# Who splits the output projection's weights, and when its second part opens, in a two-layer hybrid decoder trunk

## The edit

1. The high parts of the output units go from GpSimd to ScalarE, one in each of the attention steps 1 to 8; GpSimd keeps their low parts.
2. The low parts of the last two chunks of the input projection (four units per layer) go from VectorE to GpSimd.
3. For the first four output columns, TensorE makes the products of k-tiles 6 and 7 before it transposes the last group's heads, and keeps these four banks open; k-tiles 4 and 5 are added later.
4. ScalarE's table for Sqrt is loaded in the step after the last unit's scores instead of after the loop.

```diff
+OPENED = 4
 # plan_banks
+            if tr == groups(l)[-1]:
+                for d in range(OPENED):
+                    add(("mix", l, d))
...
-        for d in range(KT):
+        for d in range(OPENED, KT):
             add(("mix", l, d))
 # TensorE
-                def out_products(key, ks):
-
-                    o = open_job(key)
+                def out_products(key, ks, first=True, last=True):
+
+                    o = open_job(key) if first else ps[bank_of[key][0]]
...
-                    close(ins, key)
+                    if last:
+                        close(ins, key)
...
+                    if tr == groups(l)[-1]:
+                        for j in range(2):
+                            drained(pe, ("pool", l, j))
+                        for d in range(OPENED):
+                            out_products(("mix", l, d), LATE_K[:2], last=False)
                     if tr:
                         transpose_heads(l, tr)
...
-                for j in range(2):
-                    drained(pe, ("pool", l, j))
                 for d in range(KT):
-                    out_products(("mix", l, d), LATE_K)
+                    if d < OPENED:
+                        out_products(("mix", l, d), LATE_K[2:], first=False)
+                    else:
+                        out_products(("mix", l, d), LATE_K)
 # ScalarE
+                    if n == len(units(l)):
+
+                        load_table(ACT.Sqrt)
...
+                    if n in range(1, 2 * SLOTS + 1):
+
+                        m = OUT_UNITS[l][n - 1]
+                        act.wait_ge(ring_full[(m // 2) % TRUNK_RING], 16 * (m // 2 // TRUNK_RING + 1))
+                        nc.scalar.copy(out_unit(l, n - 1)[0], trunk_weights(m)).then_inc(unit_rounded, 1)
...
-                load_table(ACT.Sqrt)
-
 # VectorE
-                    if name in CHUNK_ENDS[:-2]:
+                    if name in CHUNK_ENDS[:-4]:
                         for q in range(2):
                             split_unit(2 * (CHUNK_NO["in", l, 0] + CHUNK_ENDS.index(name) + 2) + q)
 # GpSimd
-                    pool.wait_ge(ring_full[(n // 2) % TRUNK_RING], 16 * (n // 2 // TRUNK_RING + 1))
                     hi, lo = out_unit(l, i)
-                    G.tensor_copy(hi, trunk_weights(n)).then_inc(unit_rounded, 1)
                     pool.wait_ge(unit_rounded, n + 1)
...
+                for n in range(2 * CHUNK_NO["in", l, IN_CHUNKS - 2], 2 * CHUNK_NO["in", l, IN_CHUNKS - 1] + 2):
+
+                    pool.wait_ge(unit_split, n)
+                    split_unit(n)
```

More of the change, by code:

```diff
@@ L973, in out_products @@
                         cols = slice(d * P, (d + 1) * P)
-                        pe.matmul(o[:, t0:T], w_h[:, cols], mix_hi[:, k, t0:T], start=k == ks[0], stop=False)
+                        pe.matmul(o[:, t0:T], w_h[:, cols], mix_hi[:, k, t0:T], start=first and k == ks[0],
+                                  stop=False)
                         pe.matmul(o[:, t0:T], w_l[:, cols], mix_hi[:, k, t0:T], start=False, stop=False)
                         ins = pe.matmul(o[:, t0:T], w_h[:, cols], mix_lo[:, k, t0:T], start=False,
-                                        stop=k == ks[-1])
+                                        stop=last and k == ks[-1])
                         if d == KT - 1 and k != ks[-1]:
                             ins.then_inc(unit_read, 1)
-                    close(ins, key)
+                    if last:
+                        close(ins, key)
                 for n, s, c, o, v, fin, tr in unit_steps(l):
```

## The program it belongs to

```python
for l in range(2):
    h = rmsnorm(h_res, g_mix[l])
    z = h @ w_in[l]                      # 1024 -> 1792 columns
    qa, ka, va, qb, kb, vb, uc = split(z)
    o_a = sliding_window_attention(norm(qa), norm(ka), va, sinks[l], table_a)   # 8 heads
    o_b = diff_attention(norm(qb), norm(kb), vb, table_b, lam, ...)             # 4 heads
    o_c = multiscale_pool(uc, w_pool[l], pool_scale[l])                         # 256 channels
    mix = concatenate([o_a, o_b, o_c])   # 512 + 256 + 256 = 1024
    h_res = h_res + mix @ w_out[l]
    h = rmsnorm(h_res, g_ffn[l])
    h_res = h_res + (swiglu(h, ...) if l == 0 else top2_of_8_experts(h, ...))
```

## Baseline

| | |
|---|---|
| time, median of 3 (lowest, highest) | 1516.91 us (1515.41, 1517.14) |
| profiled execution: its own time, its span | 1515.77 us, 1514.1 us |
| busy: TensorE, VectorE, ScalarE, GpSimd | 95%, 79%, 66%, 7% of the span |
| mean granted TensorE clock | 0.98 of full speed |
| layer 0: attention steps, then late output part | about 83 to 152 us, then to about 167 us |
| layer 1: attention steps, then late output part | about 443 to 490 us |

### Profiler output for the unedited kernel

One profiled execution on the slowest core, in us unless ns is written; L12 is line 12 of the kernel. 1 busy time (PEld: TensorE's weight loads), 2 busy tenths in 40 slices (PEclk: granted clock), 3 DMA queues, 4 the chain that ended last, 5 costly groups with the idle time before them and its releaser, 6 DMA issues.

```text
span 1514.1 us, 22806 instructions
## 1 busy us (share of the span) xinstructions
PE 1432.5 (95%) x7750; PEld 1230.9 (81%) x7750; DVE 1191.7 (79%) x1493; ACT 1001.6 (66%) x1331; POOL 104.7 (7%) x115
## 2 busy tenths in 40 slices
PE   6888899999888899999999999999999999999994
PEld 5878799999877788888878878878878878887883
DVE  5857555544768589988989888989889998898984
ACT  4445444443544387787777778777878778878773
POOL 0180000000135010000000000000000000000001
PEclk8999899999999999999999999999999999999998
DMA  9700496455320599999999999999999999999942
GB/s 322 196 1 1 174 376 215 153 182 169 120 75 1 189 401 393 393 397 393 393 395 394 377 357 395 361 362 394 378 351 389 374 365 377 380 373 366 387 161 98
DMA packets 207320, 438.27 MB, mean 289 GB/s; under 512 B 7000, under 2 KB 55300, under 8 KB 207256
## 3 DMA queue, kind: packets, MB, share of 16 engines
q1 hardware_dynamic: 200400, 412.18, 75.3%
q0 software_dynamic: 6304, 23.78, 4.5%
q10 hardware_dynamic: 552, 1.47, 0.3%
HBM read 420.54 MB, written 16.87 MB: 289 GB/s over the span
## 4 chain that ended last, share of the span: by engine, by line
PE 64%; DVE 3%; issue 3%; ACT 1%; DMA 0%; POOL 0%; POOLq 0%; DVEq 0%; ACTq 0%
PE bank L1149 14%; PE bank L1147 13%; PE bank L1148 13%; PE bank L1174 6%; PE bank L1176 6%; PE bank L1175 6%; PE bank L1159 1%; ACT w_hi L1409 1%; DVE te_lo L1777 0%; PE bank L1115 0%; PE bank L924 0%; PE bank L974 0%; DMA ring<-y_scratch,row_u 0%; PE bank L976 0%; PE bank L975 0%
## 5 line engine op out<-in xcount | busy, mean ns | idle before, releaser
L1738 DVE TENSOR_TENSOR w_lo<-ring,w_hi 128x1024 fp32r<-128x1024 f32 x672 | 799.1, 1222 | 97.2 <-ACT w_hi L1409 81.7
L1409 ACT CAST w_hi<-ring 128x1024 fp32r<-128x1024 f32 x672 | 699.6, 1053 | 172.6 <-PE bank L1149 94.5
L1147 PE MATMUL bank<-w_hi,te_hi 128*128 128x512 f32 x896 | 353.9, 395 | 1.4 <-issue 1.4
L1149 PE MATMUL bank<-w_hi,te_lo 128*128 128x512 f32 x896 | 350.3, 391 | 0.0
L1148 PE MATMUL bank<-w_lo,te_hi 128*128 128x512 f32 x896 | 349.4, 390 | 0.0
L1149 PEld LDWEIGHTS bank<-w_hi,te_lo 128*128 128x128 f32 x896 | 168.2, 188 | 35.8
L1147 PEld LDWEIGHTS bank<-w_hi,te_hi 128*128 128x128 f32 x896 | 168.4, 188 | 35.4 <-issue 1.6
L1148 PEld LDWEIGHTS bank<-w_lo,te_hi 128*128 128x128 f32 x896 | 168.5, 188 | 34.1
L1502 DVE TENSOR_TENSOR t_lo<-ring,t_hi 128x1024 fp32r<-128x1024 f32 (+1 forms) x95 | 112.4, 1200 | 98.3 <-ACT t_hi L1240 98.3
L1174 PE MATMUL bank<-w_hi,hid_hi 128*128 128x512 f32 x448 | 179.3, 400 | 2.3 <-DVE hid_lo L1834 2.3
L1176 PE MATMUL bank<-w_hi,hid_lo 128*128 128x512 f32 x448 | 177.1, 395 | 0.0
(11 more groups left out here) (219 smaller groups left out, 1784.0 us busy)
## 6 DMA issues: line engine op xcount, KB each, us to landing
ring<-in_w_exp_gate SPq DMA_DIRECT2D x112, 1024.0 KB, 7.6
ring<-in_w_exp_up SPq DMA_DIRECT2D x112, 1024.0 KB, 8.0
ring<-in_w_exp_down SPq DMA_DIRECT2D x112, 1024.0 KB, 7.6
ring<-in_w_in SPq DMA_DIRECT2D x14, 1024.0 KB, 8.4
ring<-in_w_ffn_gate SPq DMA_DIRECT2D x11, 1024.0 KB, 11.7
ring<-in_w_ffn_up SPq DMA_DIRECT2D x11, 1024.0 KB, 10.9
x_scratch<-work POOLq DMA_DIRECT2D x2, 4352.0 KB, 27.5
ring<-in_w_out SPq DMA_DIRECT2D x8, 1024.0 KB, 5.3
```

Source lines behind the costliest of these rows:

```text
L1147: pe.matmul(o[:, :], te_hi[:, k, :], hi[:, cols], start=k == 0, stop=False)
L1149: ins = pe.matmul(o[:, :], te_lo[:, k, :], hi[:, cols], start=False, stop=k == KT - 1)
L1409: nc.scalar.copy(w_hi[:, n % SLOTS, :], unit_weights(n)).then_inc(unit_rounded, 1)
L1738: V.tensor_tensor(w_lo[:, n % SLOTS, :], unit_weights(n), w_hi[:, n % SLOTS, :].bitcast(F32), ALU.subtract).then_inc(unit_split, 1)
```

## Timing with the edit

The edit hardly moved the run time (-0.37%).

| | before | after |
|---|---|---|
| median (lowest, highest) | 1516.6 us (1515.01, 1517.20), 6 runs | 1510.46 us (1509.91, 1511.58), 6 runs |
| profiled execution's span | 1514.1 us | 1509.0 us |
| mean granted TensorE clock | 0.980 | 0.979 |

The change made the kernel faster: ratio 0.9963, 95% interval 0.9953 to 0.9974, which is 6.1 us by the medians and 5.1 us by the two profiled spans.

A forecast was written before the change was run, and what follows sets the result against it. TensorE was taken to set the attention's pace, VectorE and ScalarE to bound the unchanged expert passes. Terms -4.6 + 5.0 - 0.5 - 3.0 - 1.0 - 0.5 = -4.6 us, with 1.2 put back -3.4: 1513.5 us, range 1508.0 to 1518.5.

The forecast's parts named there:

- The late output part: Second output part: products fill layer 0's wait, 3.0 us; less half clock there, 1.0 us; layer 1's wait, 0.5 us.
- The projections: Before the pooled columns: VectorE, freed of low parts, starts the last key normalisation sooner; 2.3 us a layer, 4.6 us gained.
- The first attention steps: Eight high parts put ScalarE 0.6 us a step behind; some 2.5 us a layer lost, 5 us in all.
- The way to the other side: ScalarE's backlog halves TensorE's clock in both layers and GpSimd's low parts delay VectorE's normalisations; time ends at 1521 us.
- GpSimd ending sooner gives VectorE 0.5 us back: Attention steps: GpSimd ending 4 us sooner gives VectorE back perhaps 0.5 us.
- The clock in the first steps, 1.2 us put back: First attention steps: 1.2 us added to the forecast time for a clock that drops in the slower steps.

## Looking back

### Why the prediction was right or wrong

**Main cause.** The kernel became 6.1 us faster (1516.6 to 1510.46 us) because the products of the pooled k-tiles of four output columns now fill TensorE's wait of 3.1 us before the last heads of layer 0, and with the wait goes the half clock behind it: that stage took 19.4 us before and 14.5 us after, and the reordering alone gave 1511.46 us against 1516.4 us, a ratio of 0.9960 where the whole change has 0.9963. The other two parts cancel in the sum: the projections became 6.1 us shorter by the traces and the attention steps 5.8 us longer. The reordering does not stand by itself in the whole change, though. With ScalarE making the high parts and the reordering, but VectorE still making the projection's low parts, the kernel took 1516.51 us, no faster than before: there the attention's loss eats the gain, and the shorter projections are what pays for it. The whole change without the reordering was not timed; its share is read from the stage, which took 14.5 us in every trace with the reordering and 19.3 to 20.0 us in every trace without it.

**The time.** Forecast were 1513.5 us, from 1508.0 to 1518.5, and faster as the likeliest case. 1510.46 us is inside and faster; the forecast gain of 3.4 us was 6.1 us. By stage, forecast and then traced: projections -4.6 and -6.1 us, late output part -4.5 and -5.6 us, attention steps +5.7 (5.0 - 0.5 + 1.2) and +5.8 us. That the last pair is so near is luck, since the cause given for it was wrong.

**The late output part: right.** Forecast were 3.0 us for the filled wait, 1 us for the clock and 0.5 us in layer 1, 4.5 us together. Measured with this part alone: 4.9 us by the medians. By the traces of the whole change 4.9 us in layer 0 and 0.7 us in layer 1. The clock between 150 and 160 us went from 0.66 to 1.00, and the estimate of it was too small by about a microsecond. The wait of 1.5 us for the mix's low parts stayed, as 1.2 us.

**The projections: right in mechanism, too small in size.** The step said that VectorE, freed of two low parts, starts the last key normalisation sooner and frees TensorE's bank, for 2.3 us a layer, 4.6 us; the traces show 2.3 us in layer 0 and 3.8 us in layer 1. TensorE's waits for these banks fell from 3.5 us to 1.5 us in layer 0 and from 4.4 us to 1.5 us in layer 1, and in layer 1 the clock behind the long wait, 0.91 and then 0.75, is 1.00 now; the forecast had neither layer 1's larger waits nor its clock. With these low parts put back on VectorE in the changed kernel it took 1516.51 us, about 6 us more.

**The first attention steps: the size of the loss was near, the cause was wrong.** The step said that ScalarE falls 0.6 us a step behind, that this costs 5 us over both layers, and that it is not made good because TensorE sets the pace afterwards. ScalarE does fall behind: from the projection's end to its cast of the first group of heads it took 1.6 us longer in layer 0 and 2.1 us longer in layer 1. But of itself that is made good. In two kernels with the moved projection's low parts and the reordering, GpSimd subtracted only 16 of 1024 columns in the second four output units of each layer: the one with ScalarE's high parts took 1500.06 us, the one with them on GpSimd 1500.38 us, and the attention steps differed by 0.1 and 0.2 us, though the first heads came 1.6 and 2.1 us later in the former. What costs time is VectorE standing still until a GpSimd instruction ends, when its own has two SBUF inputs. In layer 1 the attention steps took 51.4 us with full low parts and 44.3 us with short ones in the changed kernel, 47.1 us and 44.2 us in the kernel before: of the 4.3 us that this stage lost, 4.2 us are gone with the low parts. (With full low parts it took 51.1 to 51.4 us in the three traces with ScalarE's high parts, and 47.1, 47.1, 47.2 and 50.5 us in the four with GpSimd's.) With the casts gone from GpSimd its low parts run back to back; one VectorE instruction of 0.37 us took 2.41 us, TensorE's longest wait grew from 1.6 us to 3.3 us, and its clock, 1.00 before, was 0.50 for the next 5 us. Whether it is their being back to back, or the later steps, that makes the longer pieces was not told apart; pieces of 2.31 and 2.11 us were seen in layer 0 of a kernel whose low parts had casts between them.

**The way to the other side: half seen, in the wrong place.** The forecast named two dangers: that ScalarE's backlog idles TensorE until its clock falls to half in both layers, and that GpSimd's low parts hold up VectorE's normalisations, which stand in the projection; the time would then end at 1521 us. Half clock there was in both layers (0.50 from 85 to 90, 115 to 120 and 461 to 466 us), though the first two stretches had 0.59 and 0.50 before too. The normalisations were not held up: the reciprocal of 272 columns took 1.85 us beside the low parts as before. The same two engines did meet in the attention steps, where the forecast counted only the 0.5 us given back that is judged next, and had done so already in the kernel before: with the second four low parts short it took 1509.99 us against 1517.69 us.

**GpSimd ending sooner gives VectorE 0.5 us back: not borne out.** VectorE's extra time on two-operand SBUF instructions in the attention steps fell from 5.2 us to 4.1 us in layer 0 and rose from 6.7 us to 7.8 us in layer 1, nothing in all. The step counted how long GpSimd is busy; what mattered was where its instructions meet VectorE's and how long each lasts.

**The clock in the first steps, 1.2 us put back: open.** Layer 0's attention steps took 1.5 us more after the change, with the clock at 0.50 and 0.59 from 85 to 95 us, where it had been 0.59 and 0.73. But with only the late output part reordered, which leaves these steps as they were, they took 4.1 us more than before in the one traced execution: VectorE instructions on eight columns happened to be held for 2.31 and 2.11 us, TensorE waited 2.44 and 2.63 us, and its clock was 0.54 and 0.50 from 115 to 125 us. So neither the 1.5 us nor the 2.1 us between two kernels with short low parts (69.0 us, and 71.1 us with the projection's low parts moved) can be put down to a part of the change.

**Left open.** Alone, ScalarE's high parts cost 7.1 us and the projection's low parts gained nothing; inside the whole change, taking out the former changed nothing measurable in the median and taking out the latter cost about 6 us. The traces place nearly all of that in the attention steps, where VectorE's waits and the clock decide (the projection's gain was there in the trace of every kernel that moved the low parts). Which executions meet a falling clock was not predicted by any theory here. The changed kernel ranged over 1.7 us between executions; the kernel with the reordering alone ranged over 5.4 us, that with high parts and reordering over 5.3 us, and the two kernels with the projection's low parts moved and GpSimd making both parts of the output units over 6 to 7 us. The shortest executions of the whole change without ScalarE's high parts, 1505.75 to 1507.80 us in three of seven, were below every one of the whole change; what makes them so was not found. The shortened kernels also give TensorE other numbers in the low part's place, and that this has no share in the clock was not tested.

### What to carry to other kernels

Before work goes to an engine that looks idle, look which instructions of its neighbour will run beside it: here a GpSimd instruction of 2.3 us on SBUF held a VectorE instruction of 0.2 us with two SBUF operands until it ended, so long GpSimd instructions belong where VectorE is idle or has at most one SBUF input, as in the projection here (its reciprocal kept its 1.85 us), and not beside a short chain that TensorE waits for.

A backlog on an engine that has slack later can be made good: ScalarE's 1.6 and 2.1 us here cost 0.1 and 0.2 us. A stall in the chain that TensorE waits for cost its length, and the half clock that followed on top. Filling such a wait with work that was ready returned 4.9 us here for a wait of 3.1 us.

When the parts of a change are timed alone and do not add up, compare the stages of their traces: the gain can be whole in one stage and gone in the next. And look first how far a stage that no edit touched differs between two traces: 4.1 us here, more than some of the differences to be explained.

### What the runs showed of the hardware that was not expected

- VectorE's instructions with two SBUF inputs ended with the GpSimd instruction whatever their own size: one column (usual 0.22 us) took 1.38 us and 144 columns (usual 0.37 us) 2.41 us, beside low parts of 2.33 us. A GpSimd cast held one as well: 1.09 us beside a cast of 1.03 us. With one SBUF input nothing was held: 0.31 us and 1.85 us as elsewhere.
- In the changed kernel TensorE was busy 1.72 us in one window of 5 us and was granted 0.50 of its clock in the next; with waits of at most 1.6 us and busy for 3.1 to 3.6 us of each 5 from 460 to 480 us, in the kernel before, the same stage stayed at 1.00.
- The same instructions can meet otherwise in another execution: in layer 0's attention, with nothing edited ahead of its end, TensorE's waits near 107 and 111 us of 0.60 and 1.66 us in one trace were 2.44 and 2.63 us near 110 and 115 us in another, and the stage took 72.2 us and 76.3 us.
- Four low parts per layer made short, 8 x 2.33 = 18.6 us of GpSimd's time over both layers, took 7.7 us off a kernel in which GpSimd is busy 7% of the span.
